# Macaron decoder layer: the second plain gate/up step taken by token half, the first half's sums evacuated when that half ends

### Which function is being tuned?

```python
D_MODEL, SEQ, D_FF = 1024, 1024, 2816

def _swiglu(h, w_in, w_out):
    gate, up = jnp.split(h @ w_in, 2, axis=-1)
    return (jax.nn.silu(gate) * up) @ w_out

def reference(x, ...):
    x = x + 0.5 * _swiglu(_rmsnorm(x, norm_ffn1), w_ffn1_in, w_ffn1_out)   # the change is here
    x = x + _hybrid_mixer(_rmsnorm(x, norm_mix), w_mix_in, ..., w_mix_out)
    x = x + 0.5 * _swiglu(_rmsnorm(x, norm_ffn2), w_ffn2_in, w_ffn2_out)
    return _rmsnorm(x, norm_final)
```

### Which lines change?

In step 1 the loop over the two token halves becomes the outermost: all 8 row blocks of tokens 0 to 511, gate and up, and then all 8 of tokens 512 to 1023. The matmuls are the same in number and shape. A new semaphore, `half_done`, rises at the end of the first half; the two counts of `products` of this step rise in the second half, after its rows `k = 3` and `k = 7` (before: after rows 3 and 7 of the one common pass). The wait for the second pair of split weights (`op_split`, at `k = 4`) stands in the first half. ScalarE takes the sigmoid of the first half behind its copies for `T1` and `T3`, and VectorE multiplies out that half between the low parts of `T1` and `T3`; the second half stays where both were.

```diff
--- before.py
+++ after.py
@@ -366,6 +366,7 @@
+        half_done = sem("half_done")
@@ -756,9 +757,12 @@
-            def plain_sigmoids(s):
-                act.wait_ge(products, 1 if s == 0 else 3)
-                for half in range(2):
+            def plain_sigmoids(s, halves=(0, 1)):
+                for half in halves:
+                    if s == 1 and half == 0:
+                        act.wait_ge(half_done, 1)
+                    else:
+                        act.wait_ge(products, 1 if s == 0 else 3)
                     if half == 1:
                         act.wait_ge(evacuated, 4 * s + 1)
                     elif s == 1:
@@ -841,11 +845,12 @@
             hi_raw(2, 1, A12)
             t_hi_of("T1", 0, 3)
             t_hi_of("T3", 1, 3)
+            plain_sigmoids(1, (0,))
             act.wait_ge(s2_ready, 1)
             hi_of(operand(2, 2), s2_raw[:, :])
             act.wait_ge(s1_ready, 1)
             hi_raw(2, 3, A21)
-            plain_sigmoids(1)
+            plain_sigmoids(1, (1,))
             t_hi_of("T4", 2, 4)
             hi_raw(2, 4, A11)
             act.wait_ge(s4_ready, 1)
@@ -1219,8 +1224,8 @@
-            def plain_evac(s):
-                for half in range(2):
+            def plain_evac(s, halves=(0, 1)):
+                for half in halves:
                     now = 4 * s + 2 * half
@@ -1383,10 +1388,11 @@
             lo_raw(2, 1, A12)
             weight_sums(2)
             t_lo("T1", 0, 2)
+            plain_evac(1, (0,))
             t_lo("T3", 1, 3)
             lo_of(operand(2, 2), s2_raw[:, :])
             lo_raw(2, 3, A21)
-            plain_evac(1)
+            plain_evac(1, (1,))
             hidden_pair(1)
             t_lo("T4", 2, 4)
             lo_raw(2, 4, A11)
@@ -1870,20 +1876,22 @@
             def plain_second():
                 pe.wait_ge(x_split, 2 * NT)
-                for k in range(KD):
-                    if k % KH == 0:
-                        pe.wait_ge(op_split, operand(1, 2 * (k // KH)) + 2)
-                    for i in range(2):
-                        w = ops[operand(1, 2 * (k // KH) + i) % RING]
+                for half in range(2):
+                    for k in range(KD):
+                        if half == 0 and k % KH == 0:
+                            pe.wait_ge(op_split, operand(1, 2 * (k // KH)) + 2)
+                        x_of = xc["B%d%d" % (k // KH + 1, half + 1)]
                         feats = slice(k % KH * P, (k % KH + 1) * P)
-                        for half in range(2):
-                            x_of = xc["B%d%d" % (k // KH + 1, half + 1)]
+                        for i in range(2):
+                            w = ops[operand(1, 2 * (k // KH) + i) % RING]
                             ins = product(ps[:, base_bank(1) + 2 * i + half, :],
                                           lambda a, _: w[:, a, feats],
                                           lambda b, _: x_of[:, b, k % KH, :], (k,),
                                           first=k == 0, last=k == KD - 1)
-                    if k % KH == KH - 1:
-                        ins.then_inc(products, 1)
+                        if half == 1 and k % KH == KH - 1:
+                            ins.then_inc(products, 1)
+                    if half == 0:
+                        ins.then_inc(half_done, 1)
```

### Where does the old version spend its time?

One profiled execution on the slowest core, in us unless ns is written; L12 is line 12 of the kernel. 1 busy time (PEld: TensorE's weight loads), 2 busy tenths in 40 slices (PEclk: granted clock), 3 DMA queues, 4 the chain that ended last, 5 costly groups with the idle time before them and its releaser, 6 DMA issues.

```text
span 922.1 us, 11593 instructions; the slowest of 8 cores (918.3 to 922.1 us)
## 1 busy us (share of the span) xinstructions
PE 907.4 (98%) x4446; PEld 761.6 (83%) x4446; DVE 673.3 (73%) x1006; ACT 453.2 (49%) x697; POOL 7.4 (1%) x23
## 2 busy tenths in 40 slices
PE   8999999999999999999999999999999999999997
PEld 6987888888888888888888888888889998768885
DVE  5699767677676767667558877678836876879996
ACT  7744434343434344433444444466623634678773
POOL 0000000000000000000000000000200000000000
PEclk9999999999999999999999999999999999999999
DMA  8122243633321332212898222332402424789970
GB/s 266 55 69 103 100 139 104 204 109 112 123 103 69 125 106 112 103 69 80 299 312 305 104 88 92 124 127 81 148 6 92 169 101 167 236 305 299 344 269 23
DMA packets 28440, 134.69 MB, mean 146 GB/s; under 512 B 2561, under 2 KB 2625, under 8 KB 16866
## 3 DMA queue, kind: packets, MB, share of 16 engines
q1 hardware_dynamic: 27746, 132.45, 42.0%
q10 hardware_dynamic: 288, 0.79, 0.3%
q0 software_dynamic: 352, 0.73, 0.3%
HBM read 113.25 MB, written 20.71 MB: 145 GB/s over the span
## 4 chain that ended last, share of the span: by engine, by line
PE 91%; DVE 5%; DMA 2%; ACT 1%; issue 1%; SPq 0%; DVEq 0%; ACTq 0%
PE ps L1806 84%; DMA x_nat<-in_x 2%; PE ps L2139 1%; PE ps L2029 1%; DVE bt L1152 1%; DVE xc_T L1141 1%; DVE op L1141 1%; DVE blocks L1135 1%; PE ps L2131 1%; PE ps L2093 1%; PE ps L2114 0%; PE ps L2031 0%; PE ps L1843 0%; PE ps L2222 0%; DVE blocks L1152 0%
## 5 line engine op out<-in xcount | busy, mean ns | idle before, releaser
L1806 PE MATMUL ps<-xc_T,op 128*128 128x512 f32 x960 | 224.5, 389 | 0.7 <-ACT part L680 0.6
L1806 PE MATMUL ps<-xc_B,op 128*128 128x512 f32 (+1 forms) x1008 | 216.8, 371 | 3.2 <-DVE xc_B L1141 3.2
L1806 PEld LDWEIGHTS ps<-xc_T,op 128*128 128x128 f32 x960 | 180.0, 188 | 38.9 <-ACT part L680 1.5
L1806 PE MATMUL ps<-op,op 128*128 128x512 f32 x924 | 209.7, 389 | 0.0
L1806 PEld LDWEIGHTS ps<-xc_B,op 128*128 128x128 f32 x1008 | 177.7, 190 | 35.4 <-DVE xc_B L1141 3.7
L1806 PEld LDWEIGHTS ps<-op,op 128*128 128x128 f32 x924 | 173.4, 188 | 36.2 <-DVE op L1141 0.2
L680 ACT ACTIVATE op<-raw 128x512 fp32r<-128x512 f32 x205 | 127.1, 624 | 88.5 <-PE ps L1806 86.7
L1141 DVE TENSOR_TENSOR op<-raw,op 128x512 fp32r<-128x512 f32 x205 | 139.6, 688 | 39.1 <-ACT op L680 38.8
L680 ACT ACTIVATE part<-ps 128x512 f32<-128x512 f32 x80 | 47.8, 597 | 123.6 <-PE ps L1806 123.6
L680 ACT ACTIVATE op<-zone 128x512 fp32r<-128x512 f32 x77 | 48.6, 631 | 101.1 <-PE ps L1806 98.5
L1141 DVE TENSOR_TENSOR op<-zone,op 128x512 fp32r<-128x512 f32 x77 | 53.2, 691 | 48.5 <-ACT op L680 48.3
(11 more groups left out here) (205 smaller groups left out, 927.7 us busy)
## 6 DMA issues: line engine op xcount, KB each, us to landing
raw<-in_w_in SPq DMA_DIRECT2D x43, 1024.0 KB, 7.7
raw<-hidden SPq DMA_DIRECT2D x14, 1024.0 KB, 4.8
hidden<-blocks SPq DMA_DIRECT2D x11, 1280.0 KB, 5.7
raw<-in_w_out SPq DMA_DIRECT2D x11, 1024.0 KB, 12.0
zone<-in_w_out SPq DMA_DIRECT2D x8, 1024.0 KB, 12.3
raw<-in_wm_in SPq DMA_DIRECT2D x8, 1024.0 KB, 4.8
hidden<-blocks SPq DMA_DIRECT2D x11, 512.0 KB, 2.7
raw<-hidden SPq DMA_DIRECT2D x7, 768.0 KB, 4.2
```

The lines of the kernel that those rows point to most:

```text
L1806: ins = pe.matmul(dst, w_of(a, k), x_of(b, k), start=first and k == ks[0] and (a, b) == PASSES[0], stop=last and k == ks[-1] and (a, b) == ...
```

### How fast was the old version?

| | us |
|---|---|
| runs of the kernel before: median, lowest, highest | 963.23, 924.03, 1029.18 |
| the profiled execution: its own time | 923.92 |
| span of its slowest core, core 2 (the others 918.3 to 921.5) | 922.1 |
| TensorE matmuls busy on that core | 907.4 (98%) |
| VectorE busy | 673.3 (73%) |
| ScalarE busy | 453.2 (49%) |
| DMA, mean rate | 146 GB/s |
| TensorE in the chain of work that ended last | 91% |
| VectorE in that chain | 5% |
| granted TensorE clock, mean on core 2 | 0.996 |

### What happened to the run time?

Slower: a run takes 0.59% more time than it did.

The changed kernel is slower by 0.6%: the ratio to the kernel before is 1.0059, 95% interval 1.0044 to 1.0074, so about +5.4 us (0.0059 x 923.9). Its profiled execution took 929.84 us, that of before 923.92.

A forecast was written before the change was run, and what follows sets the result against it. TensorE was taken to bound the kernel nearly everywhere. To 923.9 us, a 3.9 us wait less 1.1 us regained in step 2 added 2.8, giving 926.7, say 927 us; range 921 to 960 us.

The forecast's parts named there:

- the sum: Whole kernel: 3.9 us of added wait less 1.1 us won back gives +2.8 us, 926.7, say 927 us.
- the gap: Step 1, after a quarter: TensorE wants the second weight pair at 52.5 us, gets it at 56.45, waits about 3.9 us.
- the clock behind the gap: Behind step 1's wait: half clock for about 96 matmuls adds 21.8 us, 949 us; over 2% slower given 4% chance.
- the gain in the next step: Step 2: copies come earlier, removing a 0.62 us TensorE wait and 0.5 us of slower products, 1.1 us in all.
- the ring slots: Two slots released at three quarters of step 1, no longer at half, still before their splits are needed; no cost.

### Why the change made the kernel slower, and where the prediction went wrong

The prediction had +2.8 us (927 us) as a wait of 3.9 us for late weights less 1.1 us won back in the next step. The kernel became 0.59% slower (ratio 1.0059, 1.0044 to 1.0074), about +5.4 us. The direction of the sum was right; its size was half of what was measured.

**Main cause.** The half order asks for the second pair of split weights after a quarter of the step instead of after half of it, and VectorE, which works without a pause there, delivers it at the same time as before. TensorE waits 4.00 us on each of the eight cores. In that gap, on one core just behind it, the granted clock falls from 1.00 to 0.50 (2.4 to 1.2 GHz), and TensorE then works at 0.50 for 3 to 6 us, which costs another 2.56 us in the mean (1.65 to 3.13 by core). With the pair made earlier (its copies and subtractions moved ahead in the lists of ScalarE and VectorE) and the new order kept, wait and clock loss were both gone: step 1 took 21.79 us, as in the kernel before, and the ratio was 0.9995 (0.9985 to 1.0006).

**Right: the gap.** It was computed as the landing of the pair (56.45 us) less a quarter of the step behind its start (52.5 us), 3.9 us, and it measured 4.00. It could be read from the trace before: an operand that has 1.5 us of slack and is wanted 5.4 us earlier makes a wait of 3.9.

**Wrong: no term for the clock behind the gap.** The step that failed is the sum: it has a term for the length of the gap and none for what follows it. The prediction knew that a gap can lower the clock, but took it for an unlikely disaster of 96 matmuls at half rate, 21.8 us, and put it at nothing in the likeliest case. It was neither unlikely nor that large: all eight cores showed it, at 1.65 to 3.13 us, 2.56 in the mean. With 17 unused matmuls in the gap the clock stayed at 1.00 and step 1 took 26.09 us instead of 28.35 in the mean, and the kernel's ratio was 1.0026 (1.0016 to 1.0037). In the old loop order, with the pair held back so that TensorE waited 3.7 us, the clock fell to 0.50 as well, step 1 took 27.76 us and the ratio was 1.0055; so the loop order has no part in it, nor has the DMA burst behind the gap, which was there behind the filled gap too. The Trainium skill ("TensorE: Matmul & The Clock Gate", Part 1: The HAM clock gate) describes this as a gate that passes half the pulses unless recent activity has released it; the traces agree, with 0.50 behind the gap and 1.00 once TensorE has worked again. The same section says that the monitor does not start with the kernel, so that the point of the transition varies from run to run; the spread over the cores, 1.65 to 3.13 us behind equal gaps, is in line with that, but no run here isolates it.

**Near in size, partly by luck: the gain in the next step.** The prediction gave 1.1 us for it, since two multiplications and a sigmoid leave the tail of the step. Measured, the stretch from the end of step 1 to the sixth product of step 2 fell by 1.30 us (14.70 to 13.40). But in the run with the pair made earlier, where step 1 ended on time, the same half was multiplied out before the end too, at 67.17 us, and the stretch was 14.72 us: nothing won. VectorE has no idle time from 45 to 79 us there, so an evacuation done sooner only delays the splits behind it. It pays only where the end of step 1 is late and VectorE has a pause to fill, 4.05 us in the changed kernel: with the gap left in and all of the evacuation held to the end, the stretch was 14.05 to 14.08 us, with half of it before the end 13.40. So of the 1.30 us about 0.65 came from the late end itself, from which the prediction expected nothing, and about 0.65 from the early half, and the change won back a part of what its own gap had cost.

**Missed, without a cost: the ring slots.** The prediction let the later release of two slots come before their splits are needed. In the changed kernel ScalarE's copy into the next slot waited 4.90 us for TensorE and started at 70.38 us, and VectorE's subtraction behind it waited 0.34 us for that copy. VectorE was idle for 4.05 us just after, so nothing came of it.

**The sum as it should have stood:** 4.00 + 2.56 - 1.30 = +5.3 us; measured +5.4 (4.1 to 6.8).

### What carries over to other kernels?

Splitting a loop so that a result comes earlier also brings forward the moment at which it wants its last operand; look for that operand's landing first, and move the producer along (here two copies and two subtractions in the lists) or leave the order alone. A gap of 4 us in TensorE's work is to be charged with the clock behind it, here about 2.6 us more, not with its length alone. Work moved forward on an engine that has no idle time there wins nothing; read the idle time in front of its lines before counting a gain.

### What did the runs show of the hardware that was not expected?

Gaps of 3.7 and 4.0 us in a TensorE that had worked at full clock before were each followed by a stretch at 0.50 of the clock, on all eight cores, with a loss of 2.27 us and 2.56 us in the mean. The fall needn't lie within the gap: behind the gap of 3.7 us core 0 still had 1.00 when it started again, and fell only in the window from 61 to 63 us (mean 0.65), with matmuls running; core 5 of the changed kernel had 1.00 through the gap of 4.0 us and in the first microsecond of work behind it. And 17 matmuls whose results nobody reads, in place of the gap, made the launch faster than waiting did (1.0026 against 1.0059).
